# Seven block products in place of eight for the down projection of a two-layer encoder step

**Profile.** One profiled execution on the slowest core, in us unless ns is written; L12 is line 12 of the kernel. 1 busy time (PEld: TensorE's weight loads), 2 busy tenths in 40 slices (PEclk: granted clock), 3 DMA queues, 4 the chain that ended last, 5 costly groups with the idle time before them and its releaser, 6 DMA issues. The chain is left out here.

```text
span 3100.5 us, 47313 instructions
## 1 busy us (share of the span) xinstructions
PE 2941.4 (95%) x17916; PEld 2656.7 (86%) x17916; DVE 1519.6 (49%) x2776; ACT 1094.4 (35%) x2284; POOL 903.7 (29%) x1170
## 2 busy tenths in 40 slices
PE   8999799979899999999989997999799999999998
PEld 7777689868899999988878886888679999998887
DVE  3222188875645555533332211888566555554333
ACT  4222277752422222311133222777233222222112
POOL 1000098844344445200000000332344444441000
PEclk9999899989999999999999998999899999999999
DMA  4799577744452222342126985876432222216222
GB/s 150 174 220 245 157 267 254 246 141 123 157 169 65 85 65 78 135 149 79 47 82 190 250 208 169 289 251 221 134 104 72 65 86 65 86 51 222 80 74 87
DMA packets 477553, 448.93 MB, mean 145 GB/s; under 512 B 42080, under 2 KB 400512, under 8 KB 473104
## 3 DMA queue, kind: packets, MB, share of 16 engines
q1 hardware_dynamic: 477328, 445.90, 47.3%
HBM read 293.76 MB, written 165.81 MB: 148 GB/s over the span
## 5 line engine op out<-in xcount | busy, mean ns | idle before, releaser
L212 PE MATMUL ffn_bank<-ffn_x,ffn_w 128*128 128x320 f32 (+1 forms) x2464 | 736.4, 299 | 20.3 <-DVE ffn_p L2034 6.2
L213 PE MATMUL ffn_bank<-ffn_x,ffn_w 128*128 128x320 f32 (+1 forms) x2464 | 734.0, 298 | 0.0
L214 PE MATMUL ffn_bank<-ffn_x,ffn_w 128*128 128x320 f32 (+1 forms) x2464 | 733.8, 298 | 0.0
L212 PEld LDWEIGHTS ffn_bank<-ffn_x,ffn_w 128*128 128x128 f32 x2464 | 472.2, 192 | 23.4 <-issue 14.2
L213 PEld LDWEIGHTS ffn_bank<-ffn_x,ffn_w 128*128 128x128 f32 x2464 | 472.2, 192 | 0.1
L214 PEld LDWEIGHTS ffn_bank<-ffn_x,ffn_w 128*128 128x128 f32 x2464 | 472.2, 192 | 0.0
L213 PE MATMUL ffn_bank<-ffn_wd,ffn_hid 128*128 128x512 f32 x792 | 308.1, 389 | 0.0
L212 PE MATMUL ffn_bank<-ffn_wd,ffn_hid 128*128 128x512 f32 x792 | 308.1, 389 | 0.0
L214 PE MATMUL ffn_bank<-ffn_wd,ffn_hid 128*128 128x512 f32 x792 | 308.1, 389 | 0.0
L2059 DVE TENSOR_TENSOR ffn_hid<-ffn_hraw,ffn_hid 128x768 fp32r<-128x768 f32 (+1 forms) x72 | 64.3, 893 | 322.9 <-ACT ffn_hid L1873 322.9
L1873 ACT ACTIVATE ffn_hid<-ffn_hraw 128x768 fp32r<-128x768 f32 (+1 forms) x72 | 57.0, 791 | 406.1 <-PE ffn_bank L214 392.7
(11 more groups left out here) (263 smaller groups left out, 6269.8 us busy)
## 6 DMA issues: line engine op xcount, KB each, us to landing
ffn_raw<-in_w_gate_up SPq DMA_DIRECT2D x88, 512.0 KB, 5.3
ffn_draw<-in_w_down SPq DMA_DIRECT2D x44, 512.0 KB, 4.8
ffn_ar<-attn_turned SPq DMA_DIRECT2D x36, 512.0 KB, 5.3
fox_ks<-k_split SPq DMA_DIRECT2D x16, 1088.0 KB, 5.0
band_ks<-k_split SPq DMA_DIRECT2D x16, 1088.0 KB, 5.0
hidden<-ffn_s SPq DMA_DIRECT2D x44, 288.0 KB, 2.1
hidden<-ffn_u SPq DMA_DIRECT2D x44, 288.0 KB, 2.3
ffn_hraw<-hidden SPq DMA_DIRECT2D x32, 384.0 KB, 4.6
```

The costliest lines, as they stand in the source:

```text
L212: pe.matmul(out, xh, wh, start=first, stop=False)
L213: pe.matmul(out, xh, wl, start=False, stop=False)
L214: return pe.matmul(out, xl, wh, start=False, stop=last)
```

**Starting point.**

| what | value |
|---|---|
| time, median of 3 runs | 3098.71 us (3098.56 to 3102.47) |
| span of the profiled execution | 3100.5 us |
| PE busy | 2941.4 us (95%) |
| PEld busy | 2656.7 us (86%) |
| DVE busy | 1519.6 us (49%) |
| ACT busy | 1094.4 us (35%) |
| POOL busy | 903.7 us (29%) |
| DMA, mean over the span | 145 GB/s |

**Computes.**

```python
def swiglu(x, w_gate_up, w_down):
    gate, up = jnp.split(x @ w_gate_up, 2, axis=-1)
    return (jax.nn.silu(gate) * up) @ w_down
...
    h = x_prompt
...
        h = h + swiglu(rms_norm(h, g_ffn[l]), w_gate_up[l], w_down[l])
    y_prompt = rms_norm(h, g_final)
```

**Modification.** Rows, features and columns are each cut into two halves, except for the stream tile. The eight prompt tiles are multiplied in seven block products of 11 feature slices, in the order given by `DOWN`: sums and differences of hidden blocks and of weight blocks are formed first, and block results are added to or subtracted from the four quarters of `h`. The stream tile is multiplied in the ordinary way and rides along as a fifth tile in four of the seven products. The loops are turned round: a step is one feature slice of one product, of four or five tiles with 512 columns each, and the accumulators of all these tiles stay in their banks over 11 or 22 steps. The hidden blocks stay in SBUF; the weight block of a step is loaded in that step's turn, or two blocks where their difference is taken anew (products 7 and 5). GpSimd forms the sums of the hidden blocks and most of those of the weights, VectorE the differences of the weights for product 7. The last two steps of the last product are gone through tile by tile. In the diff a step's number is `s` or `x`.

```diff
...
@@ -1384,9 +1386,18 @@
...
-    DRAW, HRAW, RAW = 5, 3, 3
...
+
+    FC = FT // 2
+    DOWN = (1, 2, 7, 6, 4, 5, 3)
+    STEPS = len(DOWN) * FC
+    WITH_STREAMS = (1, 2, 5, 3)
+    UPPER, LOWER = (0, 1, 4, 5), (2, 3, 6, 7)
+    WS, XS = 5, 2
+    G1, G2 = (6, 7, 0, 2), (1, 3, 5, 4)
+    XG = ((0, 1), (1, 3), (3, 5), (5, 7), (7, 8), (8, 10), (10, 12), (12, 15), (15, 18), (18, 22))
...
+
+    LAST = (STEPS - 2, STEPS - 1)
+    DOWN_ORDER = [(s, j) for s in range(STEPS - 2) for j in range(tiles_in(s))]
+    DOWN_ORDER += [(s, j) for j in range(tiles_in(LAST[0])) for s in LAST]
...
+        def weight_blocks(s):
+
+
+            p, c = product_of(s), s % FC
+            b11, b12, b21, b22 = ((u * FC + c, slice(v * WC, (v + 1) * WC)) for u in range(2) for v in range(2))
+            return {1: (b11,), 2: (b21,), 7: (b22, b12), 6: (b11,), 4: (b21,), 5: (b12, b11), 3: (b22,)}[p]
+
+        def weight_loads(s):
...
+        def weight_source(s):
+
+            return tsum[:, s % FC, :] if product_of(s) in (7, 6, 4) else ws_raw[s % WS][:, 1, :]
...
+                def load_down(s):
+                    if s >= WS:
+                        sp.wait_ge(down_done, step_done(s - WS))
+                    for half_, (f, cols) in zip((1, 0), weight_blocks(s)):
+                        sp.dma_start(ws_raw[s % WS][:, half_, :], wd_v[:, f, cols]).then_inc(dw_in[s % WS], 16)
...
+                later = {WS + 2: lambda: load_back(UPPER[0]), WS + 3: lambda: load_back(UPPER[1]),
+                         WS + 4: lambda: load_back(UPPER[2]), WS + 5: lambda: load_back(UPPER[3]),
+                         WS + 6: lambda: load_lower(0), WS + 7: lambda: load_lower(1),
+                         WS + 10: lambda: load_back(LOWER[0]), WS + 11: lambda: load_back(LOWER[1]),
+                         WS + 12: lambda: load_back(LOWER[2]), WS + 13: lambda: load_back(LOWER[3]),
+                         WS + 14: lambda: load_lower(2), WS + 15: lambda: load_lower(3), WS + 17: lambda: load_lower(4)}
+                for x in range(WS, STEPS):
+                    load_down(x)
+                    if x in later:
+                        later[x]()
...
+                def weight_sum(s):
+
+                    c, raw_ = s % FC, ws_raw[s % WS]
+                    pool.wait_ge(dw_in[s % WS], weight_loads(s))
+                    if product_of(s) == 5:
+                        ins = pool.tensor_tensor(out=raw_[:, 1, :], in0=raw_[:, 1, :], in1=raw_[:, 0, :], op=ALU.subtract)
+                    else:
+                        pool.wait_ge(dwl_ready, s - FC + 1)
+                        ins = pool.tensor_tensor(out=tsum[:, c, :], in0=tsum[:, c, :], in1=raw_[:, 1, :],
+                                                 op=ALU.add if product_of(s) == 6 else ALU.subtract)
+                    ins.then_inc(t_made, 1)
...
+                for x in range(step(7, 0), step(3, 0)):
+                    p, c = product_of(x), x % FC
+                    if step(6, 0) <= x + 4 < step(3, 0):
+                        weight_sum(x + 4)
+                    if p == 7:
+                        second_x(c)
+                        if c < 7:
+                            first_x(c)
...
+                    if step(4, 7) <= x < step(4, 7) + FC:
+                        fourth_x(x - step(4, 7))
...
+                def weight_high(s):
+                    p = product_of(s)
+                    if p in (1, 2, 3):
+                        act.wait_ge(dw_in[s % WS], weight_loads(s))
+                    elif p == 7:
+                        act.wait_ge(t3_made, s % FC + 1)
                     else:
-                        act.wait_ge(prod, 2 * NB * FT if k else products(FT - 1, NB - 1, 0))
-                    act.activation(hid[k % 2][:, 0, 0:QF[q], :], hraw[k % HRAW][:, 0:QF[q], :], ACT.Copy
-                                   ).then_inc(hidh_ready, 1)
+                        act.wait_ge(t_made, s - step(6, 0) + 1)
+                    act.activation(ws[s % WS][:, 0, :], weight_source(s), ACT.Copy).then_inc(dwh_ready, 1)
+
+                def hidden_high(s):
+                    p, c = product_of(s), s % FC
+                    if p in (1, 2):
+                        act.wait_ge(hx_in[group(XG, c if p == 1 else FC + c)], 32)
+                    elif p == 4:
+                        act.wait_ge(hy_in[group(YG, FC + c)], 16)
+                    else:
+                        act.wait_ge({7: s3_made, 6: s2_made, 5: s1_made, 3: s4_made}[p], c + 1)
+                    if s >= XS:
+                        act.wait_ge(down_done, step_done(s - XS))
+                    for src, cols in hidden_of(s):
+                        last = act.activation(xs[s % XS][:, 0, cols], src, ACT.Copy)
+                    last.then_inc(dxh_ready, 1)
+
...
+                for x in range(2, STEPS):
+                    if x + 2 < STEPS:
+                        weight_high(x + 2)
+                    hidden_high(x)
+                    if x in (step(2, 0), step(6, 0), step(4, 0)):
...
+                def third_weight(c):
+                    s = step(7, c)
+                    dve.wait_ge(dw_in[s % WS], weight_loads(s))
+                    dve.tensor_tensor(tsum[:, c, :], ws_raw[s % WS][:, 1, :], ws_raw[s % WS][:, 0, :], ALU.subtract
+                                      ).then_inc(t3_made, 1)
+
+                def weight_low(s):
+                    dve.wait_ge(dwh_ready, s + 1)
+                    dve.tensor_tensor(ws[s % WS][:, 1, :], weight_source(s), f32(ws[s % WS][:, 0, :]), ALU.subtract
+                                      ).then_inc(dwl_ready, 1)
+
+                def hidden_low(s):
+                    dve.wait_ge(dxh_ready, s + 1)
+                    for src, cols in hidden_of(s):
+                        last = dve.tensor_tensor(xs[s % XS][:, 1, cols], src, f32(xs[s % XS][:, 0, cols]), ALU.subtract)
+                    last.then_inc(dxl_ready, 1)
+
...
+                for x in range(2, STEPS):
+                    if product_of(min(x + 3, STEPS - 1)) == 7:
+                        third_weight((x + 3) % FC)
+                    if x + 2 < STEPS:
+                        weight_low(x + 2)
+                    hidden_low(x)
+                    if x == step(2, 0):
...
+                def down(s, j):
+                    p, c = product_of(s), s % FC
+                    if j == 0:
+                        pe.wait_ge(dwl_ready, s + 1)
+                        pe.wait_ge(dxl_ready, s + 1)
...
+                    ins = product(pe, down_bank(s, j), x[:, 0, part], x[:, 1, part], w[:, 0, :], w[:, 1, :],
+                                  first, last, joined=True)
+                    if (s, j) in tile_done:
+                        ins.then_inc(down_done, 1)
+
...
+                for x, j in DOWN_ORDER:
+                    down(x, j)
...
```

More of the change, by code:

```diff
@@ L207, in split_low, with product @@
     return dve.scalar_tensor_tensor(low, raw, gain[:, c:c + 1], f32(high), ALU.mult, ALU.subtract)
[L210 to L214, removed]
+def product(pe, out, xh, xl, wh, wl, first, last, joined=False):
+    pe.matmul(out, xh, wh, start=first, stop=False, skip_group_check=joined)
+    pe.matmul(out, xh, wl, start=False, stop=False, skip_group_check=joined)
+    return pe.matmul(out, xl, wh, start=False, stop=last, skip_group_check=joined)
 class Chunk:
@@ L1315, in load, with squares @@
         sp.dma_start(self.g[:], self.g_ap.partition_broadcast(P)).then_inc(self.g_loaded, 16)
-    def squares(self, act, t, done, before):
-        act.wait_ge(done, before + t + 1)
-        act.wait_ge(self.norm.squared, NT + t)
+    def squares(self, act, n):
+        t = self.order[n]
+        act.wait_ge(self.norm.squared, NT + n)
         act.activation(self.norm.sq[:], self.h[:, t, :], ACT.Square,
                        accum_out=self.norm.ss[:, t:t + 1]).then_inc(self.norm.squared, 1)
[L1323 to L1330, removed]
@@ L1339, in scaled, with store @@
                                  ALU.mult, ALU.mult).then_inc(self.y_ready, 1)
[L1341 to L1343 removed]
+    def store(self, sp, n):
+        sp.wait_ge(self.y_ready, n + 1)
+        sp.dma_start(self.y_of(self.order[n]), self.norm.xn[:, n % 2, :]).then_inc(self.stored[n % 2], 16)
     def all_stored(self, sp):
@@ L1411, in piece_of, with product_of, step, tiles_in @@
         return [(t // 2 % 2, t // 4, t % 2 * P, 0, P)]
+    def product_of(s):
+        return DOWN[s // FC]
+    def step(p, c):
+        return FC * DOWN.index(p) + c
+    def tiles_in(s):
+        return 5 if product_of(s) in WITH_STREAMS else 4
+    LAST = (STEPS - 2, STEPS - 1)
+    DOWN_ORDER = [(s, j) for s in range(STEPS - 2) for j in range(tiles_in(s))]
+    DOWN_ORDER += [(s, j) for j in range(tiles_in(LAST[0])) for s in LAST]
+    tile_done, n = {}, 0
+    for s, j in DOWN_ORDER:
+        if s % FC == FC - 1 or j == tiles_in(s) - 1:
+            n += 1
+            tile_done[s, j] = n
+    def step_done(s):
+        return tile_done[s, tiles_in(s) - 1]
+    def group(groups, f):
```

(241 more changed lines are left out.)

171 lines of the change are left out of this document (83 added, 88 removed).

**Estimate beforehand.** TensorE was taken to bound the down projection. Losing 48 us a layer against 30 saved costs 36 us in two layers, plus some 3 us at the end: 3138 us, between 3075 and 3195.

**Outcome.** The edit cost 3.1% of the run time.

The kernel after takes 3197.05 us (median of 4 runs, 3185.43 to 3207.78) against 3100.59 us for the kernel before in the same comparison: a ratio of 1.0311, 95% interval 1.0284 to 1.0337. That is 96 us slower, where 3138 us was forecast; the time lies just above the stated range.

The account below looks back on a forecast made before the run.

Parts of the forecast that it names:

- The saving: Down projections: 2112 matmuls instead of 2376, so 264 go, worth 59.7 us if TensorE still never waits.
- The chain of product 7: Product 7: VectorE's weight difference waits for a load before the hidden split; 4.7 us a step, 21 us lost a layer.
- Products 6 and 4: Load, GpSimd sum, splits and a step take about 9.7 us over three steps; 0.5 us a step, 12 us lost.
- Product 5: Product 5, with two loads: about 7 us lost a layer.
- The step that failed: Before product 7: bursts of residual and hidden loads share the queue, put at 8 us a layer.
- The clock: Down-projection matmuls: every one taken at 0.226 us, with no loss put on the clock.
- The end: Last tiles: VectorE and the two store buffers set the pace, some 3 us lost.
- The rival in the prediction: Down projections: loads land in about 2 us, splits fit beneath matmuls, nearly 59.7 us saved, 3042 us; faster given 0.22.

**Why the prediction was right in direction and too low.**

The main cause of the measured outcome is that the new loop cost TensorE 160 us, more than the 59.7 us that fewer matmuls saved: 129 us of waits between steps, for operands that other engines prepare step by step, and 31 us inside the steps, 19 of them in matmuls at the lower clock. The largest single part came from program order: ScalarE and VectorE put the weight of a later step, and so a load still under way, ahead of the hidden split that the next matmul needs. With the order alone turned round the kernel took 3127.87 us instead of 3197.05, 69 us less with the same work. Two other causes, GpSimd's work beside VectorE's and a burst of loads, are measured below.

- **The saving: right.** 264 matmuls at 0.226 us, 59.7 us, was the forecast. The trace has 2112 matmuls in place of 2376, and where TensorE had no waits, in a kernel with its side work cut and reordered, a product took its computed time (30.1 us against 29.9).
- **The chain of product 7: right, in mechanism and size.** It was forecast that VectorE's weight difference for three steps ahead waits for a load and holds up the hidden split, 4.7 us a step and 21 us a layer. Steps started 4.49 us apart in the first layer, with VectorE idle 2.06 us until the weight pair landed. In the second, 4.4 us and 5.7 to 6.3 us took turns. Product 7 lost 15.4 and 19.4 us; with the three steps before it, where the same wait begins, 21.6 and 27.2 us.
- **Products 6 and 4: right in mechanism, too small.** 12 us a layer were forecast for load, GpSimd sum and splits; 19.3 and 21.2 us were lost. The sum took VectorE's splits at 0.78 us each; beside GpSimd's operations they took from 0.68 to 1.78 us there, 1.13 in the mean.
- **Product 5: 7 us a layer forecast, 8.8 and 4.2 lost.** Right in size; no run tested it by itself.
- **The step that failed: 8 us a layer for everything before product 7.** It was put down to bursts of loads in the queue. Steps 0 to 18, which are products 1 and most of 2, lost 26 and 28 us a layer. The burst of hidden loads made 12.2 and 12.7 of it (steps 1 to 3). With those loads spread out the kernel took 3178.92 us, 18 us less, and steps 1 to 3 lost 2 us. Another 10.6 and 12.3 us (steps 9 to 15) came from something that the prediction didn't have at all: GpSimd's sums and additions stretched VectorE's 512-column splits from 0.69 to 1.78 us, so that VectorE alone needed 4.7 us a step. With GpSimd's sums of hidden blocks and its additions to the residual cut to one of 512 columns the kernel took 3157.75 us, 39 us less, and these steps lost 2.2 and 3.5 us.
- **The clock: put at nothing.** The forecast took every matmul at 0.226 us. In the two down projections the granted clock was 1.00 before and 0.98 and 0.94 after, which cost 19 us, spread over the rows above.
- **The end: 3 us forecast, nothing found.** 11.4 us followed the last matmul before and 11.8 after.

Forecast losses of 96 us against 160 measured explain the time. Of the 64 us that were missing, 38 lie in steps 0 to 18 and 16 in products 6 and 4. Between the layers 4 us came back, and the 3 us at the end were not found: 3138 + 64 - 4 - 3 is 3195, within 2 us of the 3197 measured.

The rival in the prediction, that loads and splits fit beneath the matmuls and the time falls to 3042 us, was most nearly reached with all three edits together. With the order turned, the loads spread and GpSimd's side work cut down the kernel took 3068.98 us, 30 us faster than before, half of the 59.7 us. That kernel leaves out most of GpSimd's sums, so how much of the saving a complete kernel can keep is not shown; with the order turned alone it was still 29 us slower than before.

**What to carry to other kernels.**

When the loop on TensorE gets shorter steps, count for each step what the other engines must do in it and behind which wait each operation stands; a load wait ahead of a split that is needed now comes back in every step (2.06 us of VectorE's time here, 1.5 us of TensorE's). Take an engine's operation times from a stretch with the same neighbours at work: VectorE's time alone (0.69 us) says little for a stretch in which GpSimd is busy (up to 1.78 us). A few large loads that are wanted late should not stand in the queue ahead of a small one that is wanted now.

**What the runs showed of the hardware that was not expected.**

VectorE's delay beside GpSimd is a wait that doesn't grow with the width of its operation, and not a slower rate. In product 2 the mean went, with GpSimd's side work on one column and then whole, from 219 to 755 ns for 64 columns and from 756 to 1299 ns for 576, 0.54 us more for both. Single operations waited longer: one of 64 columns took 1.29 us, and one of 512 columns 1.78 us instead of 0.69, both about 1.1 us more. GpSimd's additions took 1.6 us in the mean there; its operations alone take 1.3. The Trainium skill, "SBUF — State Buffer", section "SBUF: two separate sides", says that VectorE with two SBUF inputs and a GpSimd operation that reads SBUF take a shared port pair as an exclusive lock for a whole instruction; the trace agrees, with the 64-column split that waits as long as the wide one. So a narrow operation of VectorE isn't cheap beside GpSimd.

The granted clock fell behind some waits of TensorE, and not behind others of the same length. Product 7 of the kernel after ran at 1.00 (2.4 GHz) in the first layer and 0.86, a mix of 2.4 and 1.2 GHz, in the second:

```profile
2973.40:3022.70 49.30, 37.79 (x132) 28.91 (x133) 31.70 (x34) 13.63 (x23) 29.27 (x21) 0.86 0.28 91
...
2973.40:2977.80 4.40, 4.40 (x12) 3.32 (x13) 4.24 (x6) 0.63 (x1) 3.09 (x3) 0.61 0.15 56
2977.80:2984.10 6.30, 2.96 (x13) 2.13 (x12) 2.42 (x5) 1.78 (x3) 2.51 (x3) 1.00 0.50 169
```

The last two lines are two steps in a row. The first ran at 0.61 and its slower matmuls filled all of its 4.4 us; the second ran at 1.00 and ended with 3.4 us of idle time. The next steps did the same by turns, with 2.7 and 2.8 us idle. In the first layer every such step took 4.5 us at the full clock, with 1.5 us idle. So two steps took 10.1 to 10.8 us instead of 9.0, and the product 49.3 us against 45.2: about 4 of its 19.4 us lost go with the clock. The length of the wait alone doesn't decide it. Behind an idle time of 3.5 us shortly before product 7, the clock stayed at 1.00 in the first layer and fell in the second; why stays open.
